# The first modulation product of an adaLN mLSTM block on TensorE in four 32-column groups instead of on VectorE

## The chip, the cores and the metric

One Trainium2 chip, all eight cores; each computes 128 of the 1024 output rows (64 from the front, 64 from the back of the sequence). The time is that of the slowest core in microseconds (us), the median of several executions.

## The reference

One layer, fp32, D = 1024, 1024 positions:

```python
c_act = silu(c)                                   # 1024 values
mod = c_act @ ada_w + ada_b                       # 1024 x 6144 weights
sh1, sc1, g1, sh2, sc2, g2 = split(mod, 6)
h = rms_norm(x) * (1.0 + sc1) + sh1
x = x + g1 * mlstm_mixer(h)                       # 4 heads, chunkwise, gates from h
h = rms_norm(x) * (1.0 + sc2) + sh2
x = x + g2 * swiglu(h)                            # width 2816
return rms_norm(x) * final_norm_w
```

The part that matters here is the product of `c_act` with the 1024 x 2048 weights that give `sc1` and `sh1` (8 MB), and `h` from it.

## The kernel before

Every engine has a program of its own, an order written out by hand; semaphores join them. Matmuls are made in three fp32r products (high x high, high x low, low x high; helper `three`, L1048), so each operand is first split: ScalarE writes the high half (`hH` L559, `split_high` L520), then VectorE or GpSimd the low half by a subtraction (`hL`, `split_low` L336; `POOL_LOW` lists the weight pieces whose low half GpSimd makes, WQ, WQ+1 and WK first).

The start runs so. SP issues nine slots of x (512 KB each), blocks 0 and 1 of `ada_first` among and behind them, the gate weights, piece WQ of the query weights, block 2, piece WQ+1, and then blocks 3 to 7 as one of three buffers `ada0` comes free, then WK and WK+1. Each slot of x is scaled by its norm and transposed by TensorE (L1061, banks 0 to 3); ScalarE and VectorE (`keep_xT`, L793) copy it to `xnT`, eight tiles of 128 features x 1152 positions.

Then comes the modulation, tile by tile. Block k of `ada_first` (1 MB) holds, for the 128 features of tile k, scale and shift columns: 128 partitions x 8 rows x 256. VectorE's `add_first(k)` (L757, L762) adds the eight rows, each times a column of `cact`, into a running sum, the last into `acc0`. `mod_columns(k)` on TensorE (L1072) sums `acc0` over the partitions by two matmuls with ones. ScalarE adds the bias (L550), modulates `xnT` (L556) and writes `hH` (L559). `tile_low(k)` writes `hL`: on VectorE (L767) for tiles 0 and 7, on GpSimd (L462) for the six others. TensorE then adds tile k to the queries (`queries(k)`, three matmuls of 512 columns) and to the gates (`gates(k)`, nine matmuls over 1152 positions, 36 columns of weights). After tile 7 come the queries' transposes, the key-side products `u_tile`, the gates' scans on VectorE, scores, and the rest.

ScalarE's order: high half of WQ ahead of tile 0, of WQ+1 ahead of tile 2, of WK between tiles 6 and 7. TensorE's before: `mod_columns` of 0 and 1, then for each k `queries(k)`, `gates(k)` and the columns of tile k + 2 or k + 3.

Of the kernel before, what the change touches and what calls it, by code (L numbers as in the profile page):

```python
# [5 lines left out]
F32 = mybir.dt.float32  # L6
F32R = mybir.dt.float32r
ALU = mybir.AluOpType
# [4 lines left out]
P = 128  # L13
D = 1024
S = 1024
KD = D // P
# [81 lines left out]

GATE2_UNIT = 6
MOD_BANK = (7, 4)  # L100
MOD2_BANK = (1, 2)
U_BANK = (6, 7)

# [9 lines left out]

POOL_LOW = {WQ, WQ + 1, WK, WO, WO + 2, WV, WV + 2, WOUT + 1} | {down_item(g) for g in range(NG - 1)}

DVE_TILES = (0, 7)

POOL_KEYS = (4, 5, 6)
LOW_AT = {i: sum((j in POOL_LOW) == (i in POOL_LOW) for j in range(i)) + 1 for i in range(NITEM)}
# [2 lines left out]
def build(nc, x, c_col, ada_first, ada_first_b, ada_rest, ada_gates, ada_rest_b, stream, w_gates, b_if, norm_w, final_w, chain_mask,  # L122
          out):
    with ExitStack() as ctx:
# [80 lines left out]
        def col(name, n, dt=F32):  # L205
            o = small[0]
            small[0] += (4 * n + 31) // 32 * 32
            return at(name, [P, n], o, dt)

        craw, cact, b1, mod1, mod2 = col("craw", KD), col("cact", KD), col("b1", 2 * KD), col("mod1", 2 * KD), col("mod2", 2 * KD)  # L210
        ms, sd, rstd = col("ms", 12), col("sd", 12), col("rstd", 12)
        aT, thr, den, rden = col("aT", NDC), col("thr", NH), col("den", NH), col("rden", NH)
        hms, hsd, hrs = col("hms", NH), col("hsd", NH), col("hrs", NH)
# [21 lines left out]
        ms_ok, sd_ok, rstd_ok, xn_ok = sem("ms_ok"), sem("sd_ok"), sem("rstd_ok"), sem("xn_ok")  # L235
        xt_mm, xt_act, xt_dve = sem("xt_mm"), sem("xt_act"), sem("xt_dve")
        acc0_ok, mod1_mm, mod1_ok = sem("acc0_ok"), sem("mod1_mm"), sem("mod1_ok")
        m_x, m_H, m_L, m_L_dve = sem("modulated"), sem("modulated_H"), sem("modulated_L"), sem("modulated_L_dve")
        w_H, w_L, w_L_pool = sem("w_H"), sem("w_L"), sem("w_L_pool")
        wg_H, wg_L = sem("wg_H"), sem("wg_L")  # L240
        q_mm, q_rows_ok, q_tr, q_H, q_L, g_mm, o_mm, th_ok = sem("q_mm"), sem("q_rows_ok"), sem("q_tr"), sem("q_H"), sem("q_L"), sem("gates_mm"), sem("o_mm"), sem("th_ok")
# [70 lines left out]

        def wait_tile(eng, k):

            if k in DVE_TILES:
                eng.wait_ge(m_L_dve, DVE_TILES.index(k) + 1)
            else:
                eng.wait_ge(m_L, sum(i not in DVE_TILES for i in range(k + 1)))

        def ring(n):  # L320
            return n % 2 if n < NEARLY else (n - NEARLY) % NADA
# [35 lines left out]
        @block.sync  # L357
        def _(sp):
            def load(i):
                if RAW_AT[i][1] is not None:  # L360
                    sp.wait_ge(*RAW_AT[i][1])
                sp.dma_start(raws[i][:], stream[i]).then_inc(it_in[i % NSEM], 16)

            def first(k):
                if k >= 3:
                    sp.wait_ge(acc0_ok, KD * (k - 2))
                sp.dma_start(ada0[k % 3][:], ada_first[k]).then_inc(af_in[k % 3], 16)

            def rest(n):

                if n < 2:
                    sp.wait_ge(*used(WQ + 1))
                elif n < NEARLY:
                    sp.wait_ge(ar_ok, n - 1)
                elif n < NEARLY + NADA:
                    wait_key(sp, n - NEARLY)
                else:
                    sp.wait_ge(ar_ok, n - NADA + 1)
                i = ring(n)
                sp.dma_start(early[i][:] if n < NEARLY else ada[i][:], ada_rest[n // KD, n % KD]).then_inc(ar_in[i], 16)  # L380

            def gate_piece(j):

                if j < 2:
                    sp.wait_ge(ph_mm, 4)
                else:
                    sp.wait_ge(ar_ok, NREST + 2 * (j - 1))
                sp.dma_start(gate_in[j % 2][:], ada_gates[j].rearrange("p (r n) -> p r n", r=2)).then_inc(gt_in[j % 2], 16)

            sp.dma_start(craw[:], c_col).then_inc(c_in, 16)  # L390
            for s in range(NSLOT):
                sp.dma_start(xn[:, s, :], x[s]).then_inc(x_in[s], 16)  # L392
                if s == 7:
                    first(0)
            first(1)
            sp.dma_start(wg_raw[:], w_gates).then_inc(wg_in, 16)
            load(WQ)
            first(2)
            load(WQ + 1)
            for k in range(3, KD):  # L400
                first(k)
            load(WK)
            load(WK + 1)
            for n in range(NEARLY):
                rest(n)
                if n == 5:
                    load(WO)
            for i in (WO + 2, WO + 1, WO + 3):
                load(i)
            for n in range(NEARLY, NREST):  # L410
                rest(n)
            load(WV)
            load(WV + 1)
            gate_after = {FF + 6: 0, FF + 8: 1, FF + 11: 2, FF + 13: 3}
            for i in range(WV + 2, NITEM):
                load(i)
                if i in gate_after:
                    gate_piece(gate_after[i])
                if i == FF + 3:

                    sp.wait_ge(v_mm, NH)
                    sp.dma_start(x_own[BLK:P, :], x[0][0:BLK, :]).then_inc(xo_in, 16)
                    sp.dma_start(x_own[0:BLK, :], x[NSLOT - 1][P - BLK:P, :]).then_inc(xo_in, 16)
            sp.wait_ge(hg_ok, NH)
            sp.dma_start(fwb[:], final_w.to_broadcast([P, D])).then_inc(fw_in, 16)
            for j in range(2):
                sp.wait_ge(e_out, j + 1)
                sp.dma_start(out[:, j * HALF:(j + 1) * HALF], x2[:, j * HALF:(j + 1) * HALF]).then_inc(out_done, 16)
            sp.wait_ge(out_done, 32)

        @block.gpsimd
        def _(pool):
            nc.gpsimd.memset(eps[:, 0:1], EPS).then_inc(set_ok, 1)
            nc.gpsimd.memset(eps[:, 1:2], 4.0 * EPS).then_inc(set_ok, 1)
            nc.gpsimd.memset(ones[:], 1.0).then_inc(set_ok, 1)
# [15 lines left out]
                while split and split[0] <= i:  # L451
                    split_low(pool, nc.gpsimd, split.pop(0))

            low_up_to(WQ)

            for k in range(KD):
                if k in DVE_TILES:
                    continue
                if k == 3:
                    low_up_to(WQ + 1)  # L460
                pool.wait_ge(m_H, k + 1)
                nc.gpsimd.tensor_tensor(hL[:, k, :], xnT[:, k, :], hH[:, k, :].bitcast(F32),  # L462
                                        ALU.subtract).then_inc(m_L, 1)
            low_up_to(WK)

            def start_sum(m):
# [42 lines left out]
        def _(act):  # L509
            act.dma_start(b1[:], ada_first_b).then_inc(b1_in, 16)  # L510
            act.wait_ge(c_in, 16)
            nc.scalar.activation(cact[:], craw[:], ACT.Silu).then_inc(c_act, 1)
            act.wait_ge(set_ok, 3)
            nc.scalar.copy(onesr[:], ones[:]).then_inc(c_act, 1)

# [221 lines left out]
        def _(dve):  # L737
# [8 lines left out]
                if i not in POOL_LOW:  # L746
                    split_low(dve, nc.vector, i)

            def add_first(k):

                run, rows = B[5][:, 0:2 * P], KD
                dve.wait_ge(af_in[k % 3], 16 * (k // 3 + 1))
                for r in range(rows):
                    if k or r:
                        dve.wait_ge(acc0_ok, rows * k + r)
                    if r == 0:
                        nc.vector.tensor_scalar(run, ada0[k % 3][:, r, :], cact[:, r:r + 1], None, ALU.mult).then_inc(acc0_ok, 1)  # L757
                        continue
                    if r == rows - 1 and k >= 3:
                        dve.wait_ge(mod1_mm, k - 2)  # L760
                    to = acc0[:, k % 3, :] if r == rows - 1 else run
                    nc.vector.scalar_tensor_tensor(to, ada0[k % 3][:, r, :], cact[:, r:r + 1], run, ALU.mult,  # L762
                                                   ALU.add).then_inc(acc0_ok, 1)

            def tile_low(k):
                dve.wait_ge(m_H, k + 1)
                nc.vector.tensor_tensor(hL[:, k, :], xnT[:, k, :], hH[:, k, :].bitcast(F32), ALU.subtract).then_inc(m_L_dve, 1)  # L767

            def add_rest(n):
                m, r = divmod(n, KD)  # L770
# [25 lines left out]
            for s in range(NSLOT):  # L796
# [3 lines left out]
                nc.vector.tensor_scalar(xn[:, s, :], xn[:, s, :], rstd[:, s:s + 1], None, ALU.mult).then_inc(xn_ok, 1)  # L800
                if s >= 1:
                    keep_xT(s - 1)
            add_first(0)
            keep_xT(NSLOT - 1)
            dve.wait_ge(bif_in, 32)
            nc.vector.tensor_scalar(bcol15[:], bcol[:], 1.0 / CAP, None, ALU.mult).then_inc(small_ok, 1)
            for k in range(1, KD):
                add_first(k)
                if k == 1:
                    tile_low(0)  # L810
            tile_low(KD - 1)
            dve.wait_ge(q_H, 1)
            nc.vector.tensor_tensor(qTL[:].rearrange("p h n -> p (h n)"), B[5][:],
                                    qTH[:].rearrange("p h n -> p (h n)").bitcast(F32), ALU.subtract).then_inc(q_L, 1)
# [229 lines left out]
        def _(pe):  # L1044
# [17 lines left out]
                    ins.then_inc(xt_mm, 1)  # L1062


            def mod_columns(k):
                if k >= 2:
                    pe.wait_ge(mod1_ok, 2 * (k - 1))
                cols = [B[MOD_BANK[k % 2]][:, 2 * k + m:2 * k + m + 1] for m in range(2)]

                pe.wait_ge(acc0_ok, KD * (k + 1))  # L1070
                for m in range(2):
                    ins = nc.tensor.matmul(cols[m], acc0[:, k % 3, m * P:(m + 1) * P], ones[:, 0:1], start=True, stop=True,  # L1072
                                           skip_group_check=True)
                ins.then_inc(mod1_mm, 1)
# [18 lines left out]
                return ins  # L1093

            pe.wait_ge(set_ok, 3)
            pe.wait_ge(c_act, 1)
            mod_columns(0)
            mod_columns(1)
            for k in range(KD):
                queries(k)  # L1100
                ins = gates(k)

                for ahead in ((2,), (2, 3))[k] if k < 2 else (3,):
                    if k + ahead < KD:
                        mod_columns(k + ahead)
            ins.then_inc(g_mm, 1)

            pe.wait_ge(q_rows_ok, 1)
# [300 lines left out]
```

## Time and profile before

| | us |
|---|---|
| median of 3 executions | 383.95 |
| lowest, highest | 382.82, 388.17 |
| span of the profiled execution, slowest core (core 2) | 386.6 |
| spans of the eight cores in it | 374.0 to 386.6 |

The profile is of one execution; only its span is known, 2.6 above the median of the others and inside their range. PE is TensorE's matmul side, PEld its weight loads, DVE VectorE, ACT ScalarE, POOL GpSimd, SP the engine that issues most DMAs. The granted clock (PEclk) is a share of TensorE's full speed. Names are the program's, buffer numbers left out; L numbers are lines of the kernel.

### The profile page before, as it was taken

How to read it: one execution, taken by the hardware profiler on the slowest of the kernel's cores; microseconds unless marked ns; L12 is line 12 of the kernel's file. 1: busy time of each engine (PE TensorE's matmuls, PEld its weight loads, DVE VectorE, ACT ScalarE, POOL GpSimd, SP SyncE). 2: the span in 40 equal slices, each digit the busy share in tenths (PEclk: the TensorE clock that was granted, in tenths of full speed). 3: DMA queues.
4: the chain of work that ended last, by engine and by line, in shares of the span. 5: the costliest groups of instructions: out<-in, count | busy, mean ns of one | idle time of the engine just before them, and what ended most of it. 6: DMA issues, size and time to landing. Idle time of an engine off the chain costs nothing.

```text
span 386.6 us, 3882 instructions; the slowest of 8 cores (374.0 to 386.6 us)
## 1 busy us (share of the span) xinstructions
PE 303.5 (79%) x1453; PEld 249.8 (65%) x1453; DVE 280.0 (72%) x293; ACT 194.0 (50%) x243; POOL 144.4 (37%) x62
## 2 busy tenths in 40 slices
PE   0752768699995994993998498759789889999982
PEld 0641445388895873883997495648567667888872
DVE  0878995349963889974595996795999984555534
ACT  4967569181111397300237547574466515676642
POOL 2014497303000559991007350003704654246530
PEclk9985769869997698797699579968878878888887
DMA  6999575110058533338999968999839999992001
GB/s 174 340 335 337 193 230 204 53 58 1 2 163 234 218 148 110 109 107 204 298 344 346 337 258 293 324 332 326 312 113 298 321 342 348 346 353 109 1 0 54
DMA packets 14947, 83.82 MB, mean 217 GB/s; under 512 B 2124, under 2 KB 2252, under 8 KB 7120
## 3 DMA queue, kind: packets, MB, share of 16 engines
q1 hardware_dynamic: 14416, 83.00, 64.0%
q0 software_dynamic: 368, 0.57, 1.0%
q8 instruction: 11, 0.18, 0.2%
q14 instruction: 8, 0.07, 0.1%
q10 hardware_dynamic: 144, 0.01, 0.0%
HBM read 83.04 MB, written 0.52 MB: 216 GB/s over the span
## 4 chain that ended last, share of the span: by engine, by line
DVE 29%; PE 28%; DMA 15%; ACT 11%; POOL 8%; issue 5%; SPq 2%; DVEq 0%; ACTq 0%
PE B L1048 26%; DVE acc L783 6%; DVE low L336 6%; DMA raw<-stream 6%; DMA ada<-ada_rest 5%; ACT high L520 5%; POOL PTL L490 5%; DMA ada_early<-ada_rest 4%; DVE B L762 4%; DVE F32t L919 3%; POOL hL L331 2%; POOL low L336 2%; SPq L392 1%; ACT xnT L556 1%; DVE hL L767 1%
## 5 line engine op out<-in xcount | busy, mean ns | idle before, releaser
L336 POOL TENSOR_TENSOR low<-raw,high 128x2048 fp32r<-128x2048 f32 x18 | 90.7, 5041 | 165.7 <-ACT high L520 165.7
L520 ACT CAST high<-raw 128x2048 fp32r<-128x2048 f32 x49 | 91.7, 1906 | 12.0 <-DMA raw<-stream 12.0
L336 DVE TENSOR_TENSOR low<-raw,high 128x2048 fp32r<-128x2048 f32 x31 | 85.8, 2801 | 12.9 <-ACT high L520 12.8
L1048 PE MATMUL B<-high,h2H 128*128 128x512 f32 x88 | 40.7, 462 | 3.4 <-DVE h2L L1001 3.4
L1048 PE MATMUL B<-high,h2L 128*128 128x512 f32 x88 | 38.9, 443 | 0.0
L1048 PE MATMUL B<-low,h2H 128*128 128x512 f32 x88 | 38.9, 442 | 0.0
L783 DVE SCALAR_TENSOR_TENSOR acc<-ada,cact,acc 128x1024 f32<-128x1024 f32 x16 | 25.9, 1620 | 12.5 <-DMA ada<-ada_rest 12.0
L712 ACT CAST aTH<-B 128x256 fp32r<-128x256 f32 x11 | 4.1, 373 | 48.8 <-PE B L1304 48.8
L1048 PEld LDWEIGHTS B<-high,h2H 128*128 128x128 f32 x88 | 19.9, 226 | 7.5 <-DVE h2L L1001 3.6
L1048 PE MATMUL B<-UH,hH 128*128 128x256 f32 (+1 forms) x72 | 24.8, 344 | 0.0
L762 DVE SCALAR_TENSOR_TENSOR B<-ada,cact,B 128x256 f32<-128x256 f32 x48 | 23.5, 490 | 1.7
L1061 PE MATMUL B<-ident,xn 128*128 128x128 f32 x72 | 12.5, 334 | 15.3 <-DVE xn L800 15.3
L1048 PE MATMUL B<-UH,hL 128*128 128x256 f32 (+1 forms) x72 | 24.0, 333 | 0.0
L1048 PE MATMUL B<-UL,hH 128*128 128x256 f32 (+1 forms) x72 | 24.0, 333 | 0.0
L1048 PE MATMUL B<-PTH,hH 128*128 128x256 f32 (+1 forms) x72 | 23.3, 324 | 0.3 <-POOL hL L331 0.3
L1048 PE MATMUL B<-high,aTH 128*128 128x512 f32 x44 | 19.9, 453 | 4.3 <-DVE aTL L1023 3.0
L1048 PE MATMUL B<-PTL,hH 128*128 128x256 f32 (+1 forms) x72 | 23.0, 319 | 0.0
L1048 PE MATMUL B<-PTH,hL 128*128 128x256 f32 (+1 forms) x72 | 22.9, 318 | 0.0
L1048 PEld LDWEIGHTS B<-high,h2L 128*128 128x128 f32 x88 | 19.7, 224 | 4.2
L1048 PEld LDWEIGHTS B<-low,h2H 128*128 128x128 f32 x88 | 19.8, 225 | 3.9 <-issue 0.3
L1061 PEld LDWEIGHTS B<-ident,xn 128*128 128x128 f32 x72 | 10.4, 173 | 17.1 <-issue 11.0
L1048 PE MATMUL B<-high,hH 128*128 128x512 f32 x24 | 12.0, 498 | 11.4 <-DVE hL L767 5.5
(200 smaller groups left out, 742.8 us busy)
## 6 DMA issues: line engine op xcount, KB each, us to landing
raw<-stream SPq DMA_DIRECT2D x49, 1024.0 KB, 12.5
ada<-ada_first SPq DMA_DIRECT2D x8, 1024.0 KB, 8.2
ada<-ada_rest SPq DMA_DIRECT2D x16, 512.0 KB, 8.8
xn<-x SPq DMA_DIRECT2D x9, 512.0 KB, 10.3
ada_early<-ada_rest SPq DMA_DIRECT2D x8, 512.0 KB, 4.7
gate_rows<-ada_gates SPq DMA_DIRECT2D x4, 1024.0 KB, 11.5
nwb<-norm_w POOLq DMA_DIRECT2D x1, 512.0 KB, 11.5
x_own<-x SPq DMA_DIRECT2D x2, 256.0 KB, 5.3
```

What stands on the lines that cost most here:

```text
L331: vec.tensor_tensor(slot_of(hL, s), xn[:, s, :].rearrange("p (k n) -> p k n", n=P), slot_of(hH, s).bitcast(F32), ALU.subtract).then_inc(k_ ...
L336: vec.tensor_tensor(lows[i][:], raws[i][:], highs[i][:].bitcast(F32), ALU.subtract).then_inc(w_L_pool if i in POOL_LOW else w_L, 1)
L392: sp.dma_start(xn[:, s, :], x[s]).then_inc(x_in[s], 16)
L490: nc.gpsimd.tensor_tensor(PTL[:, cols], PT[:, cols], PTH[:, cols].bitcast(F32), ALU.subtract).then_inc(p_L, 1)
L520: nc.scalar.copy(highs[i][:], raws[i][:]).then_inc(w_H, 1)
L556: nc.scalar.activation(xnT[:, k, :], xnT[:, k, :], ACT.Identity, scale=mod1[:, 2 * k:2 * k + 1], bias=mod1[:, 2 * k + 1:2 * k + 2]).then_i ...
L712: nc.scalar.copy(aTH[g % 2][:].rearrange("p f n -> p (f n)"), B[2 + g % 2][:, 0:DV]).then_inc(at_H, 1)
L762: nc.vector.scalar_tensor_tensor(to, ada0[k % 3][:, r, :], cact[:, r:r + 1], run, ALU.mult, ALU.add).then_inc(acc0_ok, 1)
L783: nc.vector.scalar_tensor_tensor(acc[m % 2][:], row, cact[:, r:r + 1], acc[m % 2][:], ALU.mult, ALU.add).then_inc(ar_ok, 1)
L919: nc.vector.scalar_tensor_tensor(F32t[:, d, :], rs[:], mod1[:, 2 * d + 1:2 * d + 2], F32t[:, d, :], ALU.mult, ALU.add).then_inc(f_ok, 1)
L1048: ins = nc.tensor.matmul(out_ap, lhs[a], rhs[b], start=first and i == 0, stop=last and i == 2, skip_group_check=True)
L1061: ins = nc.tensor.transpose(B[(2 * s + j) % 4][:, k * P:(k + 1) * P], xn[:, s, d * P:(d + 1) * P], ident[:])
```

## The change

The condition `cact` is written into column 0 of each of eight 32-column blocks of zeros, `cz`. A block of weights is then multiplied on TensorE: `matvec(k)` is eight plain fp32 matmuls, stationary `cz[:, r, :]` (128 x 32), moving the 256 columns of row r, with row r's output in the 32 partitions `32 * (r % 4)` of bank 5 or 3. VectorE's `keep_first(k)` copies the 256 columns to `acc0`, and `mod_columns(k)` sums over the partitions as before. All eight tile lows are VectorE's; GpSimd keeps WQ, WQ+1 and WK. The orders of TensorE and VectorE around it are new. SP's blocks 3 to 7 wait for `matvec` instead of VectorE's eighth addition.

```diff
+        cz = at("cz", [P, KD, 32], cz_at)
             def first(k):
                 if k >= 3:
-                    sp.wait_ge(acc0_ok, KD * (k - 2))
+                    sp.wait_ge(mv_mm, k - 2)
...
         def _(pool):
+            nc.gpsimd.memset(cz[:], 0.0).then_inc(cz_zero, 1)
...
-            low_up_to(WQ)
-
-            for k in range(KD):
-                if k in DVE_TILES:
-                    continue
-                if k == 3:
-                    low_up_to(WQ + 1)
-                pool.wait_ge(m_H, k + 1)
-                nc.gpsimd.tensor_tensor(hL[:, k, :], xnT[:, k, :], hH[:, k, :].bitcast(F32),
-                                        ALU.subtract).then_inc(m_L, 1)
             low_up_to(WK)
...
+            act.wait_ge(c_act, 1)
+            act.wait_ge(cz_zero, 1)
+            nc.scalar.copy(cz[:, :, 0:1], cact[:].unsqueeze(2)).then_inc(cz_ok, 1)
...
-            def add_first(k):
...
+            def keep_first(k):
+
+                dve.wait_ge(mv_mm, k + 1)
+                if k >= 3:
+                    dve.wait_ge(mod1_mm, k - 2)
+                nc.vector.tensor_copy(acc0[:, k % 3, :], B[MV_BANK[k % 2]][:, 0:2 * P]).then_inc(acc0_ok, 1)
...
-            add_first(0)
             keep_xT(NSLOT - 1)
+            keep_first(0)
+            keep_first(1)
...
-            for k in range(1, KD):
-                add_first(k)
-                if k == 1:
-                    tile_low(0)
-            tile_low(KD - 1)
+            for k in range(KD):
+                if k + 2 < KD:
+                    keep_first(k + 2)
+                tile_low(k)
...
+            def matvec(k):
+
+                pe.wait_ge(af_in[k % 3], 16 * (k // 3 + 1))
+                if k >= 2:
+                    pe.wait_ge(acc0_ok, k - 1)
+                for r in range(KD):
+                    q = 32 * (r % QUAD)
+                    ins = nc.tensor.matmul(B[MV_BANK[k % 2]][q:q + 32, 0:2 * P], cz[:, r, :], ada0[k % 3][:, r, :], start=r < QUAD,
+                                           stop=r >= KD - QUAD, skip_group_check=True)
+                ins.then_inc(mv_mm, 1)
...
-                pe.wait_ge(acc0_ok, KD * (k + 1))
+                pe.wait_ge(acc0_ok, k + 1)
...
-            pe.wait_ge(c_act, 1)
+            pe.wait_ge(cz_ok, 1)
+            matvec(0)
+            pe.wait_ge(xt_dve, NSLOT)
+            matvec(1)
             mod_columns(0)
-            mod_columns(1)
             for k in range(KD):
+                if k + 2 < KD:
+                    matvec(k + 2)
+                if k + 1 < KD:
+                    mod_columns(k + 1)
                 queries(k)
                 ins = gates(k)
-
-                for ahead in ((2,), (2, 3))[k] if k < 2 else (3,):
-                    if k + ahead < KD:
-                        mod_columns(k + ahead)
```

## Rows read from the trace of the kernel before

**Rows 1.** The page's first line
```profile
span 386.6 us, 3882 instructions; the slowest of 8 cores (374.0 to 386.6 us)
```

**Rows 2.** The chain that ended last, 0 to 140 us: start, us, what
```profile
8.93 22.08 DMA raw<-stream
...
31.09 1.90 ACT high L520
...
38.73 0.49 DVE B L757
...
68.39 3.80 DVE hL L767
...
72.32 3.51 PE B L1048 x12
...
109.13 4.25 DMA ada_early<-ada_rest
```

**Rows 3.** Groups by line and form, 0 to 110 us
```profile
L762 DVE SCALAR_TENSOR_TENSOR B<-ada,cact,B 128x256 f32<-128x256 f32 x48 | 23.5, 490 | 1.7
L462 POOL TENSOR_TENSOR hL<-xnT,hH 128x1152 fp32r<-128x1152 f32 x6 | 15.9, 2665 | 8.5 <-ACT hH L559 8.5
...
L556 ACT ACTIVATE xnT<-xnT,mod 128x1152 f32<-128x1152 f32 x8 | 10.8, 1351 | 0.4
...
L559 ACT CAST hH<-xnT 128x1152 fp32r<-128x1152 f32 x8 | 9.2, 1153 | 0.3
...
L767 DVE TENSOR_TENSOR hL<-xnT,hH 128x1152 fp32r<-128x1152 f32 x2 | 6.6, 3314 | 5.0 <-ACT hH L559 5.0
...
L793 DVE COPY xnT<-B 128x512 f32<-128x512 f32 x9 | 6.2, 685 | 1.0 <-PE B L1061 1.0
...
L550 ACT ACTIVATE mod<-B,b 128x1 f32<-128x1 f32 x16 | 3.3, 257 | 8.0 <-PE B L1072 8.0
```

**Rows 4.** Timeline of VectorE and GpSimd around their lows
```profile
33.07 4.52 POOL L336 TENSOR_TENSOR low<-raw,high 128x2048 fp32r<-128x2048 f32 x1 [5.06 <-ACT high L520]
...
35.96 2.85 DVE L767 TENSOR_TENSOR hL<-xnT,hH 128x1152 fp32r<-128x1152 f32 x1 [0.80 <-ACT hH L559]
...
66.36 4.60 POOL L336 TENSOR_TENSOR low<-raw,high 128x2048 fp32r<-128x2048 f32 x1
```

**Rows 5.** Timeline of TensorE, marks of the rounds
```profile
25.84 1.97 PE L1061 MATMUL B<-ident,xn 128*128 128x128 f32 x8 [1.86 <-DVE xn L800]
...
30.59 0.99 PE L1072 MATMUL B<-ones,acc 128*128 128x1 f32 x4 [2.78 <-DVE acc L762]
...
38.95 0.77 PE L1048 MATMUL B<-high,hH 128*128 128x512 f32 x1 [2.72 <-DVE hL L767]
...
43.05 0.55 PE L1072 MATMUL B<-ones,acc 128*128 128x1 f32 x4
...
64.77 0.47 PE L1048 MATMUL B<-high,hH 128*128 128x512 f32 x1
...
67.10 0.45 PE L1048 MATMUL B<-high,hH 128*128 128x512 f32 x1
```

**Rows 6.** Busy time and granted clock (PEclk) in stretches
```profile
27.80:31.00 3.20, 0.42 (x3) 0.44 (x3) 3.02 (x8) 0.00 (x0) 0.20 (x1) 0.50 1.00 351
...
39.00:43.00 4.00, 4.00 (x12) 2.12 (x13) 3.64 (x9) 2.04 (x2) 2.66 (x1) 0.53 0.48 178
...
60.00:64.00 4.00, 2.94 (x16) 1.88 (x16) 3.72 (x8) 3.41 (x6) 2.92 (x2) 1.00 0.77 281
...
232.50:235.10 2.60, 2.52 (x11) 1.21 (x9) 1.31 (x5) 2.23 (x9) 0.00 (x0) 1.00 0.85 356
```

**Rows 7.** Timeline of TensorE, four records of plain fp32 matmuls
```profile
233.14 1.88 PE L1255 MATMUL B<-acc,ones 128*128 128x512 f32 x4
```

**Rows 8.** Landings of the ada_first blocks; waits of SP's queue, 0 to 80 us
```profile
DMA to landing us min/median/max: 5.8/8.2/24.2
...
SPq L380 <- PE B L1048: 15.0, 1, 15.0
```

More of the change, by code:

```diff
@@ L100 @@
 MOD_BANK = (7, 4)
+MV_BANK = (5, 3)
+QUAD = 4
 MOD2_BANK = (1, 2)
@@ L114 @@
 POOL_LOW = {WQ, WQ + 1, WK, WO, WO + 2, WV, WV + 2, WOUT + 1} | {down_item(g) for g in range(NG - 1)}
-DVE_TILES = (0, 7)
 POOL_KEYS = (4, 5, 6)
@@ L208, in col @@
             return at(name, [P, n], o, dt)
-        craw, cact, b1, mod1, mod2 = col("craw", KD), col("cact", KD), col("b1", 2 * KD), col("mod1", 2 * KD), col("mod2", 2 * KD)
+        cz_at = small[0]
+        cz = at("cz", [P, KD, 32], cz_at)
+        small[0] += 1024 + 32
+        craw, cact, b1, mod1, mod2 = col("craw", KD), at("cact", [P, KD], cz_at + 1024), col("b1", 2 * KD), col("mod1", 2 * KD), col("mod2", 2 * KD)
         ms, sd, rstd = col("ms", 12), col("sd", 12), col("rstd", 12)
@@ L237, in build @@
         acc0_ok, mod1_mm, mod1_ok = sem("acc0_ok"), sem("mod1_mm"), sem("mod1_ok")
-        m_x, m_H, m_L, m_L_dve = sem("modulated"), sem("modulated_H"), sem("modulated_L"), sem("modulated_L_dve")
+        m_x, m_H, m_L = sem("modulated"), sem("modulated_H"), sem("modulated_L")
+        cz_zero, cz_ok, mv_mm = sem("c_zero"), sem("c_columns"), sem("matvec_mm")
         w_H, w_L, w_L_pool = sem("w_H"), sem("w_L"), sem("w_L_pool")
@@ L313, in wait_tile @@
         def wait_tile(eng, k):
-            if k in DVE_TILES:
-                eng.wait_ge(m_L_dve, DVE_TILES.index(k) + 1)
-            else:
-                eng.wait_ge(m_L, sum(i not in DVE_TILES for i in range(k + 1)))
+            eng.wait_ge(m_L, k + 1)
         def ring(n):
@@ L452, in low_up_to @@
                     split_low(pool, nc.gpsimd, split.pop(0))
-            low_up_to(WQ)
-            for k in range(KD):
-                if k in DVE_TILES:
-                    continue
-                if k == 3:
-                    low_up_to(WQ + 1)
-                pool.wait_ge(m_H, k + 1)
-                nc.gpsimd.tensor_tensor(hL[:, k, :], xnT[:, k, :], hH[:, k, :].bitcast(F32),
-                                        ALU.subtract).then_inc(m_L, 1)
             low_up_to(WK)
@@ L747, in low @@
                     split_low(dve, nc.vector, i)
-            def add_first(k):
[L751 to L763, printed above, removed]
+            def keep_first(k):
[3 more added lines that the diff above has]
+                nc.vector.tensor_copy(acc0[:, k % 3, :], B[MV_BANK[k % 2]][:, 0:2 * P]).then_inc(acc0_ok, 1)
             def tile_low(k):
                 dve.wait_ge(m_H, k + 1)
-                nc.vector.tensor_tensor(hL[:, k, :], xnT[:, k, :], hH[:, k, :].bitcast(F32), ALU.subtract).then_inc(m_L_dve, 1)
+                nc.vector.tensor_tensor(hL[:, k, :], xnT[:, k, :], hH[:, k, :].bitcast(F32), ALU.subtract).then_inc(m_L, 1)
             def add_rest(n):
```

## The prediction

> **What bounds the kernel now.** I read the page first [rows 1], then the chain that ended last over the first 140 us [rows 2], then the groups of instructions there [rows 3]. The chain has three parts. Up to 31 us it is a DMA: piece WQ, issued at 8.93, lands after 22.08 us, because nine slots of x and two blocks of modulation weights are ahead of it. Then, from the release of tile 0 to the last gate matmul (38.73 to 75.84), it is VectorE: block after block of eight multiply-adds at 0.49 us, 4.26 us a block, an end that looks ready to be cut. From there on everything follows the last gate matmul: queries, rows, scores. I call the start of queries(k) q(k) and the gates after it g(k). The question is only when the last g ends; it is 75.84 now (72.32 + 3.51).
>
> The timeline of TensorE [rows 5] gives the marks: q(0) starts at 38.95, q(5) at 64.77, q(7) at 72.32. So five rounds took 25.8 us (5.2 each) and the tail from q(5) to the end 11.1. The rounds are longer than 4.26 since GpSimd's low half of WQ+1 stood in its queue between tile lows.
>
> **Part 1: what goes.** 64 VectorE instructions of 0.49 us [rows 3], and six tile lows of 2.66 us on GpSimd [rows 3]. ScalarE keeps its work: 0.41 (two mod columns) + 1.35 + 1.15 = 2.95 us a tile [rows 3], 23.6 for eight, plus three high halves of 1.90 [rows 2]. That floor (31.1 + 29.3 = 60.4 for the last high tile, against 68.4 now) is the gain one would hope for: some 8 us.
>
> **Part 2: the order that comes in.** The wait lists matter more than the busy times. On TensorE round k is matvec(k+2), mod_columns(k+1), queries(k), gates(k). On VectorE it is keep_first(k+2), then tile_low(k). queries(k) waits for tile_low(k), which is queued behind keep_first(k+2), which waits for matvec(k+2), and that stands on TensorE behind gates(k-1). So for k = 1 to 5 these run one after another, with nothing of the next round beside them but mod_columns (0.55): q and g; matvec; keep; low; hand-offs. Before, the condition's sum ran on VectorE beside q and g; now it sits in a circle with them. The two columns of mod_columns and ScalarE's 2.95 us fit inside a round and set nothing.
>
> The terms of a round. q plus g: 2.3 us at full clock (64.77 to 67.10), 4.1 at the low one (38.95 to 43.05) [rows 5]. Keep: the copy of 512 columns out of PSUM takes 0.685 and a 256-column operation 0.49 [rows 3]; I take 0.45 (0.4 to 0.5). Low on VectorE: the group says 3.3 mean, but both were held up. GpSimd's low ran 33.07 to 37.59, and VectorE's, begun at 35.96, ended 38.81, 1.2 after that; again 66.36 + 4.60 = 70.96 and an end at 72.19 [rows 2, 4]. So it costs 1.25 alone and waits for the whole GpSimd instruction otherwise. Hand-offs: 0.14 from VectorE to TensorE (38.81 to 38.95), some 0.05 the other way. Keep, low and hand-offs: 1.9.
>
> The matvec is not in the trace. Eight fp32 matmuls of 256 columns are 16 records, since an fp32 matmul shows as two: four records for two of 512 columns took 1.88 us, so 0.43 apart (the last one's end is drawn out), at full clock [rows 6, 7], so 0.21 each here. From below, four groups fully side by side: 16 x 0.21 / 4 = 0.85. From above, nothing side by side: 3.4 (twice these at the low clock). I take the middle mechanism: both records of one matmul go to the same 32 columns and can't overlap; in an in-order queue only the second record of one runs beside the first of the next. That makes 9 steps of 16, 1.9 us. It is nearer to the row, where records follow each other at full length, than the lower end is. A switch between the grouped and the whole array shows nowhere; I put it at nothing, since matmuls of 36 and of 128 columns follow each other without a gap now (64.77 to 67.10 holds both), and at most at a hand-off, 0.14 each way, 1.4 over five rounds, which the range holds.
> The Trainium skill (TensorE: Matmul & The Clock Gate, Part 3: Packing small matmuls) gives 2.38x for three column groups; four at that rate, as an estimate from the page, would make 1.1 us, and the round 0.8 shorter than mine. No row here shows it. The page TensorEngine Tiling (Array Packing), Key Properties, has it that changing the tiling mode drains the array, which would speak against short bursts like this one, twice a round.
>
> A round is then 2.3 + 1.9 + 1.9 = 6.1 us, against 5.2 now.
>
> **Part 3: the sum to the last gate.** Start: transposes end at 27.8 [rows 5], clock low [rows 6]. matvec(0) and (1) need 3.8 us at full clock; with four us at the low level first, they end near 33.6, mod_columns(0) at 34.2 instead of 31.6 [rows 5]. Mod, modulate and high take 3.1: tile 0 is ready at 37.4 (now 35.9 [rows 4]), but GpSimd's low of WQ holds VectorE to 37.6 anyway, so q(0) stays at 38.95. The weights don't delay it: block 2, issued at 9.62, lands at the latest 24.2 later, 33.8 [rows 8], and the next blocks are issued when matvec(0), (1), (2) end (about 31.6, 33.6, 36), near the 30.5 and 35.2 of now.
> Round 1 has an extra: ScalarE makes the high half of WQ+1 after tile 1 (about 40.5 to 42.4), GpSimd takes 4.5 for its low (to 46.9), and tile_low(1), ready to start at 43.7, waits for it: 3.2. TensorE idles 4 us meanwhile, and q(1), g(1) run at the low clock: 1.8 more. q(5) starts at 38.95 + 5 x 6.1 + 3.2 + 1.8 = 74.4, against 64.77: +9.6.
> Tail: tile 6 is high at q(5) + 1.8; the high half of WK takes to + 3.7, mod and tile 7 to + 6.7; GpSimd's low of WK, begun at + 3.7, holds VectorE to + 8.3; low 1.25, hand-off 0.14, then q(7) and g(7) at 3.5 as now: + 13.2, against 11.1: +2.1, as the seventh columns come only after g(5).
> Sum: +11.7. The other edits cost nothing: one more memset on GpSimd (0.3 by its neighbours) and one small ScalarE copy lie before the first transposes at 11.1; without that cover they are 0.5. VectorE's slot copy, no longer behind add_first(0), comes 2 us earlier and nobody waits for it. On SP the loads of WK and WK+1 stand behind blocks 6 and 7, issued near 54; ScalarE wants WK near 76.
>
> **Part 4: does it reach the end?** The loads after this stage are released by it: SP waited 15.0 us for the last queries before the first ada_rest row [rows 8], and the DMA waits later in the chain (4.25 at 109.13 [rows 2]) are rows issued as buffers come free, so they move along. I see nothing that starts by itself, and pass 11.7 on whole. The profiled span is 386.6 [rows 1], 2.6 above the median of the three times, 383.95 (the highest is 388.17); the shift is added to the median: 395.6. A profile would then show a span near 398.
>
> **The rivals.** (a) The groups run fully side by side: matvec 0.85 (0.85 to 1.1). Rounds of 5.0 to 5.3, the same wait on GpSimd: +5 to +8, 389 to 392. For it: nothing in the array is shared between the groups by the code; against it: the two-record form. (b) Not slower: matvec 0.85, and tile_low(1) starts before GpSimd's WQ+1 low, so that it isn't held and TensorE stays at the high clock: q(5) at 64.2, end near 77.3, +1.5, 385.5. It decides itself at about 42.4 us, when both want to start. The full gain of 8 us would need ScalarE to be the bound, which the circle excludes unless keep_first doesn't hold up tile_low. (c) No overlap at all: matvec 3.4, rounds 7.6, start 2.7 later: +21, 405. (d) The clock: the bubble of 1.9 in each round lets TensorE fall to the low level: rounds near 9.8, +28, 412. Against it: from 60 to 64 TensorE had about the same share of work (2.94 of 4.00 us) and the granted clock stayed at 1.00 [rows 6].
> That the change does what it says on VectorE is not in doubt: the multiply-adds are gone; the doubt is only what stands in their place.
>
> **How the numbers follow.** My forecast (rounds of about 6.1) gets 0.42, (a) 0.25, (b) 0.10, (c) 0.15, (d) 0.08. Range: (b) and (d) are left out, 0.18; (a)'s lower end less half a microsecond for the median gives 388.5, (c)'s upper end 406. What a measurement here can tell from no change is about 2%, 7.7 us: slower by more than that are my forecast, (c), (d) and a part of (a): 0.74. Within it: the rest of (a) and (b), 0.21; faster: 0.05, for a mechanism that I don't see.
>
> **What the profile after would show.** The last gate near 87 to 88 instead of 75.84. In each of rounds 1 to 5, one after another with no overlap: gates, matvec, a 256-column copy, a 1.25 us low, queries. Start-to-start of queries 6.1 (5.1: rival (a); 7.6: (c)). Sixteen matvec records in 1.9 us at full clock. tile_low(1) and tile_low(7) at 3 to 5 us, ending 1.25 after a GpSimd low. SP's wait ahead of the ada_rest rows longer by the same shift. I am wrong if the keep and the low prove not to be in the circle, if the clock doesn't rise with grouped matmuls, or if a later stage waits for DMA bytes rather than for releases and takes the delay in.

## The result and the profile after

The changed kernel takes 398.2 us (median of four, 396.3 to 399.0), the kernel before 385.1 beside it: a ratio of 1.034, 95% interval 1.029 to 1.039. It is slower by 13 us. The forecast was 395.6, 388.5 to 406. Ratios leave out executions in which one die took over 1% longer than the other at a lower granted clock, or that were over 1.5% above the fastest; the profiled executions of e4 to e7 below are of that kind, so of them only marks up to the last gate are read.

The page of the changed kernel, its first line and the chain by line:

```profile
span 396.7 us, 4085 instructions; the slowest of 8 cores (383.7 to 396.7 us)
...
PE B L1037 18%; DVE low L340 9%; DVE acc L772 7%; DMA ada<-ada_rest 6%; DMA ada<-ada_first 6%; ACT high L518 6%; POOL PTL L485 4%; POOL low L340 4%; DMA ada_early<-ada_rest 4%; DVE hL L756 3%; DVE F32t L908 3%; PE B L1061 2%; SPq L396 1%; POOLq L126 1%; POOL hL L335 1%
```

The chain in order of time (start, us, what), against [rows 2]:

```profile
10.64 23.85 DMA ada<-ada_first
34.53 1.76 PE B L1061 x16
...
36.66 2.04 DVE hL L756
...
38.83 4.50 PE B L1037 x12
43.33 1.90 PE B L1061 x16
...
45.60 2.26 DVE hL L756
...
47.99 4.06 PE B L1037 x12
52.05 1.05 PE B L1061 x16
...
53.46 1.36 DVE hL L756
...
54.96 4.06 PE B L1037 x12
59.02 1.04 PE B L1061 x16
...
60.43 1.36 DVE hL L756
...
61.92 4.06 PE B L1037 x12
...
85.32 3.94 PE B L1037 x12
```

Where the chain before was one VectorE multiply-add after another, it now goes round: twelve query and gate matmuls, sixteen matvec records, a short hand-off with the copy in it, VectorE's low, and again. The ada_first landing (10.64) is block 2, which matvec(2) waits for until 34.53, and queries start at 38.83, against 38.95 in [rows 5] (median of the eight cores 38.0 and 38.2). So nothing was lost at the start. From 47.99 the round is 6.96 to 6.98 us: 54.96, 61.92, 68.89, 75.87. The last gate ends at 89.26, against 75.84 [rows 2].

Busy time and granted clock of TensorE in stretches (columns as in [rows 6]: span, PE, PEld, DVE, ACT, POOL, PEclk, DMA share, GB/s):

```profile
28.40:30.30 1.90, 1.90 (x34) 0.87 (x33) 1.12 (x2) 0.27 (x1) 1.23 (x2) 1.00 0.98 319
...
55.00:58.70 3.70, 3.70 (x10) 1.82 (x11) 0.00 (x0) 1.58 (x2) 0.00 (x0) 0.54 1.00 421
58.90:61.90 3.00, 1.66 (x22) 0.94 (x21) 1.69 (x2) 1.21 (x3) 0.00 (x0) 1.00 0.37 123
61.90:65.90 4.00, 3.98 (x12) 2.11 (x12) 0.00 (x0) 1.71 (x2) 0.00 (x0) 0.57 0.34 96
65.90:68.90 3.00, 1.63 (x23) 0.98 (x21) 1.69 (x2) 1.31 (x3) 0.00 (x0) 1.00 0.56 221
...
75.80:79.00 3.20, 2.89 (x16) 1.91 (x16) 1.36 (x1) 3.17 (x3) 0.00 (x0) 1.00 0.00 0
```

The clock swings against the need. While TensorE works through queries and gates without a pause (55.0 to 58.7, 61.9 to 65.9) it has 0.54 and 0.57, close to the lower of its two levels (1.2 GHz) most of the time; in the stretch with the matvec, the columns and the idle time it has 1.00 (2.4 GHz). Which part gets the low clock isn't fixed: q(5) ran at 1.00 (75.8 to 79.0), and on three other cores one round did, which then took 5.4 us instead of 6.97 (core 4: queries at 46.89 and 52.28). Nor is it enough that TensorE idled for 1.4 us just before. The idle time ahead of q(5) is the same 1.37 as ahead of q(2) to q(4), and the kernel before has 1.32 ahead of the columns of tile 7, with q(5) at full clock behind them:

```profile
75.87 0.47 PE L1037 MATMUL B<-high,hH 128*128 128x512 f32 x1 [1.37 <-DVE hL L756]
```

```profile
64.33 0.58 PE L1072 MATMUL B<-ones,acc 128*128 128x1 f32 x4 [1.32 <-DVE acc L762]
```

VectorE's timeline, the copies and lows of rounds 1 and 2, and GpSimd's low of WQ+1 beside them:

```profile
45.26 0.42 DVE L752 COPY acc<-B 128x256 f32<-128x256 f32 x1 [6.57 <-PE B L1061]
45.60 2.25 DVE L756 TENSOR_TENSOR hL<-xnT,hH 128x1152 fp32r<-128x1152 f32 x1
53.12 0.42 DVE L752 COPY acc<-B 128x256 f32<-128x256 f32 x1 [5.28 <-PE B L1061]
53.46 1.35 DVE L756 TENSOR_TENSOR hL<-xnT,hH 128x1152 fp32r<-128x1152 f32 x1
```

```profile
42.12 4.52 POOL L340 TENSOR_TENSOR low<-raw,high 128x2048 fp32r<-128x2048 f32 x1 [4.64 <-ACT high L518]
```

The copy takes 0.42, the low 1.35 alone. In round 1 the low takes 2.25: GpSimd's ends at 46.64, VectorE's 1.21 later, as in [rows 4].

The mark "last gate" below is the start of the queries' transposes, which follow the last gate matmul; it is given as the median of the eight cores of the profiled execution, as cores differ by 2 to 5 us. It is 75.3 before and 87.4 after, +12.1; VectorE's copy of the decay columns, much later, 131.3 and 142.9, +11.6; the output's transposes in the mixer 235.1 and 247.1, +12.1. The delay reaches the end whole.

### The profile page after: what moved, and what is told of

It reads as the page before. It is cut to its first block, busy times and chain, and to the rows that moved or that the text cites. A ratio compares the mean times of both kernels' runs of the same rounds, so it can differ in the third digit from the quotient of the medians.

```text
span 396.7 us, 4085 instructions; the slowest of 8 cores (383.7 to 396.7 us)
## 1 busy us (share of the span) xinstructions
PE 308.1 (78%) x1581; PEld 245.7 (62%) x1581; DVE 261.4 (66%) x243; ACT 194.8 (49%) x244; POOL 132.8 (33%) x57
## 4 chain that ended last, share of the span: by engine, by line
DVE 29%; PE 21%; DMA 17%; ACT 12%; POOL 10%; issue 7%; SPq 2%; POOLq 1%; DVEq 0%; ACTq 0%
PE B L1037 18%; DVE low L340 9%; DVE acc L772 7%; DMA ada<-ada_rest 6%; DMA ada<-ada_first 6%; ACT high L518 6%; POOL PTL L485 4%; POOL low L340 4%; DMA ada_early<-ada_rest 4%; DVE hL L756 3%; DVE F32t L908 3%; PE B L1061 2%; SPq L396 1%; POOLq L126 1%; POOL hL L335 1%
## 5 line engine op out<-in xcount | busy, mean ns | idle before, releaser
L340 POOL TENSOR_TENSOR low<-raw,high 128x2048 fp32r<-128x2048 f32 x18 | 94.6, 5255 | 196.7 <-ACT high L518 196.7
L340 DVE TENSOR_TENSOR low<-raw,high 128x2048 fp32r<-128x2048 f32 x31 | 88.1, 2874 | 12.9 <-ACT high L518 12.9
L1037 PE MATMUL B<-high,h2H 128*128 128x512 f32 x88 | 38.3, 435 | 2.7 <-DVE h2L L990 2.7
L1037 PE MATMUL B<-low,h2H 128*128 128x512 f32 x88 | 36.5, 415 | 0.0
L1037 PE MATMUL B<-high,h2L 128*128 128x512 f32 x88 | 36.4, 414 | 0.0
L1037 PE MATMUL B<-high,hH 128*128 128x512 f32 x24 | 11.7, 487 | 18.7 <-DVE hL L756 13.4
L752 DVE COPY acc<-B 128x256 f32<-128x256 f32 x8 | 3.4, 425 | 33.9 <-PE B L1061 33.9
L1037 PE MATMUL B<-high,aTH 128*128 128x512 f32 x44 | 18.8, 426 | 8.7 <-DVE aTL L1012 5.5
L1037 PEld LDWEIGHTS B<-high,h2H 128*128 128x128 f32 x88 | 17.9, 204 | 6.9 <-DVE h2L L990 3.1
L1037 PEld LDWEIGHTS B<-high,h2L 128*128 128x128 f32 x88 | 18.0, 204 | 4.2
L1037 PEld LDWEIGHTS B<-low,h2H 128*128 128x128 f32 x88 | 18.0, 205 | 3.8 <-issue 0.2
```

The source lines that it names most:

```text
L340: vec.tensor_tensor(lows[i][:], raws[i][:], highs[i][:].bitcast(F32), ALU.subtract).then_inc(w_L_pool if i in POOL_LOW else w_L, 1)
L1037: ins = nc.tensor.matmul(out_ap, lhs[a], rhs[b], start=first and i == 0, stop=last and i == 2, skip_group_check=True)
```

## The experiments

| kernel | last gate, us (shift) | ratio to before | 95% interval |
|---|---|---|---|
| before | 75.3 | 1 | |
| the change | 87.4 (+12.1) | 1.034 | 1.029 to 1.039 |
| e1 low ahead of copy | 75.7 (+0.4) | 1.0055 | 1.001 to 1.010 |
| e2 filler matmuls | 82.1 (+6.8) | 1.022 | 1.017 to 1.026 |
| e3 one column group | 98.0 (+22.7) | 1.065 | 1.059 to 1.070 |
| e4 lows on GpSimd | 82.1 (+6.8) | 1.021 | 1.011 to 1.030 |
| e5 = e1, WK's high later | 71.9 (-3.4) | 0.991 | 0.984 to 0.998 |
| e6 one round ahead | 75.2 (-0.1) | 1.000 | 0.992 to 1.008 |
| e7 = e6, WK's high later | 70.0 (-5.3), again 70.0 | 0.988; again 0.985 | 0.977 to 0.999; 0.975 to 0.994 |
| e8 before, WK's high later | 71.1 (-4.2) | 0.995 | 0.989 to 1.001 |
| e9 = e7, matvec behind gates | 68.5 (-6.8) | 0.982 | 0.974 to 0.990 |

The shift is against the kernel before; where a gain is given in us from ratios, it is their difference times 385. The theory: VectorE's order closes a circle (O), and the idle stretch in it takes TensorE's clock down (C). Rivals: the lows don't belong on VectorE (L), or the matmuls for the condition are too much work for TensorE (M). The first four ran together, then e5 to e8, then e9 with e7 again; within such a group they share the runs of the kernel before, and between groups only ratios are compared.

**e1: tile_low ahead of keep_first.** Each kernel from e1 to e4 is the change with the edit shown.

```diff
             for k in range(KD):
+                tile_low(k)
                 if k + 2 < KD:
                     keep_first(k + 2)
-                tile_low(k)
```

> The changed kernel with one edit: on VectorE tile_low(k) stands ahead of keep_first(k+2). Theory O (the order: gates, matvec, copy, low, queries run in a circle, 6.97 us a round): the circle opens; what is left is mod_columns to high tile to low, 4.6 us over two rounds' worth, rounds of 4.2 to 5.5, last gate near 75 to 79 instead of 89.3, time 384 to 388. Theory M (matmuls for the condition are simply extra work for TensorE): no change in order helps, time stays within 2 us of 398. Theory L (the lows on VectorE are what costs): the same, 396 to 399.

386.7 us, ratio 1.0055. Two swapped lines win back 11 us, with the same instructions. What is left against the kernel before is 0.1 to 1.0%. The chain of e1 in a later round:

```profile
52.46 0.55 PE B L1072 x4
...
53.03 0.42 ACT mod L548 x2
...
53.54 1.36 ACT xnT L554
...
54.92 1.16 ACT hH L557
...
56.11 1.37 DVE hL L756
...
57.61 2.48 PE B L1037 x12
```

The copy is out of it. What binds is columns, ScalarE's four steps, low, queries of the same tile: 4.6 us from the end of the columns (53.01) to the queries (57.61). As mod_columns(k+1) stands ahead of queries(k), one such stretch serves two rounds; queries start at 48.96, 52.87, 57.61, 61.49. And q plus g takes 2.5, not 4.06, so the 11 us hold the gain of the open circle and that of the clock together; e2 takes them apart. M and L, which both said 396 or more, fall: the work is unchanged and so is the engine of the lows.

**e2: filler in the idle stretch.** Six more matmuls in rounds 1 to 5, whose output nobody reads.

```diff
                 if k + 1 < KD:
                     mod_columns(k + 1)
+                if 1 <= k <= 5:
+                    for _ in range(6):
+                        nc.tensor.matmul(B[MV_BANK[(k + 1) % 2]][:, 2 * P:4 * P], onesr[:],
+                                         wgH[:].rearrange("p k n -> p (k n)")[:, 0:2 * P], start=True, stop=True,
+                                         skip_group_check=True)
```

> The changed kernel with six more matmuls (256 columns, fp32r, into unused columns of a free bank, read by nobody) after mod_columns in rounds 1 to 5, where TensorE idles 1.4 us. Theory C (the idle stretch in each round takes the clock down for the queries and gates behind it): q plus g falls from 4.0 to 2.3 to 3 us, rounds from 7.0 to 5.3 to 6, the last gate 5 to 8 us earlier, time 390 to 393, though work is added. Rival (the low clock has nothing to do with the idle stretch): rounds stay at 7.0 or grow, time 398 to 400.

391.8 us, ratio 1.022 against 1.034 for the change: 5 us faster, by adding work. TensorE's timeline of round 3 and two windows:

```profile
57.49 1.07 PE L1061 MATMUL B<-ada,cz 128*32 128x256 f32 x16
58.49 0.61 PE L1072 MATMUL B<-ones,acc 128*128 128x1 f32 x4
58.96 0.95 PE L1108 MATMUL B<-wgH,onesr 128*128 128x256 f32 x6
60.46 0.47 PE L1037 MATMUL B<-high,hH 128*128 128x512 f32 x1 [0.55 <-DVE hL L756]
```

```profile
54.00:60.00 6.00, 5.35 (x43) 3.37 (x41) 2.28 (x3) 3.41 (x6) 0.00 (x0) 1.00 0.74 210
60.00:66.00 6.00, 4.99 (x39) 3.24 (x40) 2.00 (x3) 3.57 (x5) 0.00 (x0) 1.00 0.75 266
```

The six matmuls (L1108) fill 58.96 to 59.9 and leave 0.55 idle instead of 1.37. The granted clock is 1.00 from q(2) on, q plus g 2.5, the round 5.4. Nothing of the circle is changed, so C alone is worth some 5 of the 13 us (4.7 by the ratios, 5.3 at the last gate). What brings it on is a round that leaves TensorE idle for 1.4 us again and again; whether the idle time or the missing work counts isn't shown, as the filler changes both. Rounds 0 and 1 of e2, with idle stretches of 1.0 and 2.6 us ahead of the queries, still have q plus g at 4.5.

**e3: one column group.** All eight matmuls in the same 32 columns.

```diff
-                    q = 32 * (r % QUAD)
+                    q = 0
```

with start and stop at the first and last of the eight, a copy of 32 partitions, and a sum over 32.

> The changed kernel with all eight matmuls of a matvec in the same 32 columns (the copy then takes 32 partitions, and mod_columns sums over 32). If the four groups run side by side in the changed kernel (1.04 us a matvec), this takes 3.4 us at full clock, up to 6 at the low one, so 2.4 to 4 more in each of five rounds and 3 to 5 at the start: time 412 to 420. If four groups bring nothing (the matvec is bound by something else, such as reading the weights), it stays at 1.0 to 1.3 and the time at 398 to 400. A denser TensorE could also bring the clock up and give a part back: then 405 to 410.

408.0 us. The chain:

```profile
54.74 3.58 PE B L1061 x16
...
58.69 1.35 DVE hL L756
...
60.18 3.99 PE B L1037 x12
64.16 3.61 PE B L1061 x16
```

3.58 us a matvec instead of 1.04, both at a granted clock of 1.00: four groups run 3.4 times as fast as one, nearly side by side; what keeps them from the full four times isn't shown. At 0.22 a record the sixteen follow each other at full length only when they share columns. The time is below the 412 to 420 expected, and within the 405 to 410 of its last sentence: in rounds 0 and 4 q plus g was at the high clock (2.49), and 3.3 to 4.0 in the others.

**e4: lows of tiles 1 to 6 back on GpSimd.**

```diff
             for k in range(KD):
                 if k + 2 < KD:
                     keep_first(k + 2)
-                tile_low(k)
+                if k in DVE_TILES:
+                    tile_low(k)
```

and the old loop in GpSimd's program.

> The changed kernel with the lows of tiles 1 to 6 back on GpSimd, in their old places. Theory O: the low no longer stands behind the copy, so the circle is open for rounds 1 to 6; rounds are set by GpSimd (2.66 a tile, 4.5 more for WQ+1) and by mod_columns to high to low to queries, 5.9 us over two rounds: 4 to 5.5 each; time 384 to 390. Theory L (VectorE is the better place for the lows and the loss is elsewhere): within 2 us of 398 or above.

395.0 us, ratio 1.021 with a wide interval, above the 384 to 390 expected. (The L of that expectation is worded the other way round from the L above: there the lows are right on VectorE.) The chain:

```profile
48.24 2.62 POOL hL L472
50.86 4.54 POOL low L345
55.40 2.59 POOL hL L472
...
58.12 2.51 PE B L1053 x12
```

The circle is open, but tile 2 (48.24), WQ+1 (50.86) and tile 3 (55.40) stand one behind the other on GpSimd. So opening the circle this way gives back only some 5 of the 13 us (1.021 against 1.034), and with GpSimd's work in this order VectorE is the better engine for the lows once they aren't behind the copy: e1 is 6 us faster by the ratios, and the intervals don't meet. Another order on GpSimd wasn't run.

**e5 and e8: ScalarE's high half of WK behind tile 7**, in the kernel of e1 and in the kernel before.

```diff
-                if k == 6:
+                if k == 7:
                     split_high(WK)
```

> The kernel with tile_low ahead of keep_first, and the high half of WK on ScalarE moved from between tiles 6 and 7 to behind tile 7. Theory T (the tail is ScalarE's 1.9 for WK and the hold of tile_low(7) by GpSimd's low of WK, 4.5 from then): tile 7 is ready 1.9 earlier and its low takes 1.36, not 2.9, so the last gate comes 3.0 to 3.5 earlier than in the swap alone (76.9), time 380 to 384. Rival: the low of WK comes too late for the key-side products (it would end near 76 to 78, they start 3 us after the last gate) and takes most of it back: within 1 us of the swap alone.

> The kernel before the change with the high half of WK behind tile 7, nothing else. Theory T: there too tile 7 is ready 1.9 earlier and its low is not held (3.8 to 1.3): last gate 3 to 4 us earlier, time 380 to 381. If it does the same for both kernels, it is no merit of the matmuls and has to be taken off their account. Rival: other work is late then (GpSimd's low of WK), and it stays within 1 us.

The last gate moves a little more than said, by 3.8 in e5 against e1, by 4.2 in e8. The times: 0.991 and 0.995, e8's interval reaching 1.001, so e8's 380 to 381, 1% below the kernel before, isn't confirmed. Part of the gain of e5, then, has nothing to do with the matmuls. In e8 the chain leaves the gates for the low of WK, which now ends at 73.8, after the last gate, as its rival feared:

```profile
69.25 4.57 POOL low L336
```

So the last gate isn't what the rest waits for any more, and less than half of the 4.2 us is left in the time. The end of e5's chain: the low of tile 7 is no longer on it, the last 24 matmuls go through in one run.

```profile
65.82 6.37 PE B L1037 x24
```

**e6 and e7: one round further ahead.** On VectorE `keep_first(2)` is added ahead of the loop, and `tile_low(k)` stands ahead of `keep_first(k+3)`; e7 has WK's high half behind tile 7 besides. TensorE's order:

```diff
             mod_columns(0)
+            mod_columns(1)
+            matvec(2)
             for k in range(KD):
-                if k + 2 < KD:
-                    matvec(k + 2)
-                if k + 1 < KD:
-                    mod_columns(k + 1)
+                if k + 3 < KD:
+                    matvec(k + 3)
+                if k + 2 < KD:
+                    mod_columns(k + 2)
```

> tile_low ahead of keep_first, and matvec and mod_columns one round further ahead (matvec(k+3), mod_columns(k+2), queries(k), gates(k)). Theory: with the swap alone the rounds (4.3 mean) are bound by mod_columns to modulated to high to low to queries; one round more ahead leaves TensorE's own work, 2.5 + 1.0 + 0.5 = 4.0 us at full clock, less for the last rounds, which have no matvec: queries of tile 5 near 60, last gate at 72 to 74, time 380 to 383. Rival: the denser order runs into ScalarE or the landing of the weight blocks, and nothing is won over the swap alone (384 to 388).

> Both: one round further ahead, and the high half of WK behind tile 7. If each does what it should the last gate comes at 68 to 71, time 376 to 380, faster than the kernel before by 1 to 2%. If the low of WK then comes too late for the key-side products, 379 to 382.

Rounds are 3.9, TensorE's own work, as expected, but e6 is no faster than the kernel before (1.000), which its expectation missed, because matvec(3) now stands ahead of the first queries and its block hasn't landed:

```profile
39.97 1.93 PE L1062 MATMUL B<-ada,cz 128*32 128x256 f32 x16 [4.92 <-DMA ada<-ada_first]
```

4.9 us of idling, of which some 4 are lost: queries start at 42.71 instead of 37.6 to 39. e7 has the last gate at 70.0 and 0.988 and 0.985 in two groups of runs. It is the low of WK that now ends late there, as its chain has it:

```profile
65.77 1.82 ACT high L518
...
67.66 4.57 POOL low L340
...
72.36 4.35 PE B L1038 x24
```

**e9: matvec behind the gates.** As e7, but with matvec(k+3) behind gates(k), mod_columns(k+2) between queries and gates, and VectorE's low one tile ahead of the copy. VectorE's order:

```diff
+            tile_low(0)
-            for k in range(KD):
-                if k + 2 < KD:
-                    keep_first(k + 2)
-                tile_low(k)
+            for k in range(KD - 1):
+                tile_low(k + 1)
+                if k + 3 < KD:
+                    keep_first(k + 3)
```

> As e7, but each matvec(k+3) stands behind gates(k), mod_columns(k+2) between queries(k) and gates(k), and on VectorE tile_low(k+1) ahead of keep_first(k+3). Theory: in e7 matvec(3) held up the first queries from 37 to 42.3 while its weight block was still landing (it came at 39.6); here it lands under q(0) and g(0), so q(0) starts at 37 to 39 and the last gate comes at 66 to 68 instead of 69.7: ratio to the kernel before 0.978 to 0.985. Rival: the rounds get a bubble elsewhere (copy after matvec, or ScalarE at 2.95 us a tile plus 1.9 for WQ+1), and the last gate stays at 69 to 70, ratio 0.988.

> The kernel e7 once more, on the same chip as e9: ratio 0.985 to 0.992, last gate 69 to 70, so that the two can be compared.

380.8 us against 386.2, ratio 0.982 (0.974 to 0.990); e7 beside it 0.985. Queries start at 38.44 and from 44.98 follow at 3.84 us a round; the last gate ends at 68.5, half a microsecond later than expected:

```profile
33.47 1.93 PE L1063 MATMUL B<-ada,cz 128*32 128x256 f32 x16 [3.98 <-DMA ada<-ada_first]
38.44 0.77 PE L1039 MATMUL B<-high,hH 128*128 128x512 f32 x1 [3.04 <-DVE hL L756]
...
48.82 0.50 PE L1039 MATMUL B<-high,hH 128*128 128x512 f32 x1
...
52.66 0.50 PE L1039 MATMUL B<-high,hH 128*128 128x512 f32 x1
...
68.55 0.60 PE L1116 MATMUL B<-ident,q_rows 128*128 128x128 f32 x4
```

It beats both kernels, the one before by 1.8% and the change by 5% (ratio of the ratios). But e9 has WK's high half moved too, and e8 gets 0.5% from that alone; what the matmuls themselves are worth, e9 against e8, is then some 1.3% (0.982 and 0.995, from two groups of runs, with intervals that just meet). That e9 is better than e7 the two times don't settle (their intervals overlap); the last gate is 1.5 earlier, but in both the chain goes on through the low of WK (66.53 + 4.56 = 71.1 in e9).

## Why the prediction came out as it did

**The circle (Part 2): shown.** The order gates, matvec, copy, low, queries is read off the chain, and e1, which swaps two lines, takes 11 of the 13 us away. Some 5 of these are the clock, which the forecast didn't have in its rounds. That a copy ahead of a low closes the circle was the step that gave the sign.

**The matvec, 1.9 us: wrong.** It takes 1.04 at full clock in the chain, near the lower end. The argument (both records of one matmul in the same columns, in-order) fails, and e3 shows what each record costs when columns are shared: 3.58 for sixteen. So the size of rival (a) was right. The Trainium skill (TensorE: Matmul & The Clock Gate, Part 3: Packing small matmuls) has 2.38x for three groups, a case that no run here has; four gave 3.4x.

**q plus g, 2.3 us at full clock: wrong.** It took 4.50 in round 0 and 4.06 in rounds 1 to 4. The case against rival (d) was a stretch of the kernel before with much work in it at 1.00; one such stretch, with a single idle time of 1.32 in and behind it, did not speak for rounds that each come back with 1.4 us idle. e2 shows the cause as far as it is known: fill the idle stretch and q plus g is 2.5. Rival (d) had the mechanism, but 9.8 a round was too much, as it put the matvec at the low clock too; it ran at the high one.

**The hold of tile_low(1), 3.2 us: 0.9.** GpSimd's low of WQ+1 lay under q(0) and g(0), which took 4.5.

These three nearly cancel. Over the five rounds (38.83 to 75.87, 37.0 us; forecast 35.5) q plus g are 20.8 instead of 13.3, matvecs 6.0 instead of 9.5, the wait and low of tile 1 2.3 instead of 4.5. A forecast of 6.1 for rounds that measured 6.97 is near by luck of two errors.

**The start: right in time, for the reason given only in part.** 38.83 against 38.95. Matvecs 0 and 1 took 1.9 together at full clock, not 3.8 and more, so tile 0 was ready at 35.8 instead of 37.4. But the copy of block 2 came first, and block 2 landed at 34.49, so the low began at 36.66; GpSimd's low of WQ, until 37.47, then held it to 38.69, as forecast. On four of the eight cores this hold is under 0.2 us, and block 2 alone sets the start, which the forecast had ruled out.

**The tail, 13.2: 13.4 measured** (75.87 to 89.26), with its parts: low of tile 7 held (82.25, 2.94), q(7) and g(7) 3.94. e5 and e8 show that WK's place makes up 3.8 to 4.2 of it.

**Passing on whole: right for the change.** Across most kernels the shift of the last gate and of the time go together: +0.4 and +2.1 us (e1), +6.8 and +8.3 (e2), +22.7 and +25 (e3), -6.8 and -7.1 (e9; ratio times 385). The exception is e8, -4.2 and -1.8 (-4.2 to +0.5), where the low of WK takes over.

**A misreading that the sum didn't use.** The rounds of the kernel before took 5.2 us not because of GpSimd's low of WQ+1. The columns of tile 7 stand ahead of q(5) on TensorE and wait for the last of VectorE's blocks (64.33, above), and from 38.73 to there are six blocks of 4.26 us, 25.6 for five rounds.

## What to carry to other kernels

When work moves from one engine to another, write down for each engine what stands behind each wait, and follow the arrows until they come back: a copy placed one line too early behind another engine's result can cost more than the work that was saved. Price the matmuls next to such a wait at both levels of the clock, since idle time that comes back in every round can be paid again in the work behind it. Operands that are ready by the time they are needed in one order may still be landing in the next.

## What the runs showed of the hardware

- Plain fp32 matmuls of 32 columns in four column groups: 16 records of 256 columns in 1.04 us at the high clock, in 1.9 where the granted clock was low (0.55, 43.4 to 45.2 us); in one group 3.58. Between them and the full-width matmuls around them no gap shows.
- A round of 7 us with 1.4 us of idling in it had the granted clock at 0.54 to 0.57 through most of its queries and gates and at 1.00 in its slack; with six filler matmuls and 0.55 us of idling it stayed at 1.00 throughout, and q plus g fell from 4.06 to 2.5. Idle time of the same length was also followed by full clock, ahead of q(5) in both kernels (1.32 and 1.37 us).
- A two-input subtraction on VectorE (both from SBUF) waits for a GpSimd subtraction of weights (128 x 2048, both inputs from SBUF too) under way: in all 184 such meetings between 30 and 100 us, over all kernels and cores, it ends 1.20 to 1.30 us after it, against 1.33 to 1.36 for the whole of it alone. Copies and multiply-adds with one side in PSUM don't wait: a copy takes 0.42 and a multiply-add 0.49 beside GpSimd and without it.
